# First head of the retention stage: keys scaled ahead of the input tile's square, tiles squared and normed one chunk earlier

### What does this kernel compute?

```python
def hybrid_layer(x, ret_state0, pos, norm_mix_g, w_in, ...):
    xn = rms_norm(x, norm_mix_g)          # every input tile is squared, normed, transposed
    z = xn @ w_in
    q, k, v, g, gu, gv, a_ret, a_gm = jnp.split(z, SPLIT_IDX, axis=-1)
    q = rotary(q.reshape(B, T, RET_HEADS, RET_DK), pos)
    k = rotary(k.reshape(B, T, RET_HEADS, RET_DK), pos) * (RET_DK ** -0.5)
    ...
    o, new_state = retention(q, k, v, ret_state0)
    ...

def step(state, qkv):                     # retention: per head, 16 chunks of 128 tokens
    qc, kc, vc = qkv
    scores = jnp.einsum('bthd,bshd->bhts', qc, kc) * intra_decay[None]
    o = (jnp.einsum('bhts,bshv->bthv', scores, vc)
         + jnp.einsum('bthd,bhdv->bthv', qc, state) * q_decay)
    new_state = chunk_decay * state + jnp.einsum('bthd,bthv->bhdv', kc * k_decay, vc)
    return new_state, o
```

### Which lines change?

In head 0, ScalarE scales the keys of a chunk (`kdt`) first and squares an input tile behind that, where it squared one ahead of it; the tile is that of one chunk later (c + 8 in step c). VectorE norms tile c + 8 behind the gating of chunk c, where it normed tile c + 7 ahead of the state update. GpSimd's `rstd` follows the new numbering. The transposes, copies and loads of input tiles keep their places.

```diff
@@ ScalarE, ahead of the loop
         x_square(6)
+        x_square(7)
         for n in range(N):
...
             eng.activation(out=kdt[n % 2], in_=bfbank(6)[:, 0:256], func=AF.Copy, scale=cst[:, 132 + h:133 + h]).then_inc(kd_ok, 1)
+            if h == 0 and c + XAHEAD + 1 < NT:
+                x_square(c + XAHEAD + 1)
             if c == 1 and h > 0:
                 o_copy_s(h - 1)
             if n + 1 < N:
...
-            if n == 0:
-                x_square(7)
             eng.activation(out=sq, in_=PS[:, 6, :], func=AF.Square, scale=DV ** -0.5, accum_out=stat[:, 4 + n % 4:5 + n % 4]).then_inc(o_sq, 1)
...
                 eng.copy(out=Sb, in_=S).then_inc(sb_ok, 1)
-            if h == 0 and c + XAHEAD + 1 < NT:
-                x_square(c + XAHEAD + 1)
@@ VectorE
             if n == 0:
                 x_norm(5)
                 x_norm(6)
-            if h == 0 and c + XAHEAD < NT:
-                x_norm(c + XAHEAD)
+                x_norm(7)
...
             STT(out=go[n % 2], in0=PS[:, 6, :], scalar=stat[:, 4 + n % 4:5 + n % 4], in1=sg[n % 3], op0=ALU.mult, op1=ALU.mult).then_inc(go_ok, 1)
+            if h == 0 and c + XAHEAD + 1 < NT:
+                x_norm(c + XAHEAD + 1)
@@ GpSimd
-        for i in range(XAHEAD):
+        for i in range(XAHEAD + 1):
             rstd(i, trow(i), i % 4, eps0, x_sq, x_ve, x_rs)
...
-            if h == 0 and c + XAHEAD < NT:
-                i = c + XAHEAD
+            if h == 0 and c + XAHEAD + 1 < NT:
+                i = c + XAHEAD + 1
                 rstd(i, trow(i), i % 4, eps0, x_sq, x_ve, x_rs)
```

### What did one profiled run look like?

How to read it: one execution, slowest core, us unless ns; L and a number is a source line. 1 busy time by engine, 2 the same in 40 slices (tenths; PEclk the granted TensorE clock), 3 DMA queues, 4 the chain that set the end, 5 groups by cost and what they waited for, 6 DMA issues and landing times.

```text
span 1506.3 us, 23678 instructions; the slowest of 8 cores (1497.6 to 1506.3 us)
## 1 busy us (share of the span) xinstructions
PE 1454.6 (97%) x8110; PEld 738.7 (49%) x8110; DVE 705.6 (47%) x854; ACT 523.0 (35%) x921; POOL 217.2 (14%) x443
## 2 busy tenths in 40 slices
PE   5799999999999999999999999999999999999997
PEld 4344444444444445555555555455544555455543
DVE  2566667766767762111266744463234222322256
ACT  3476465555555561111344411254100111011122
POOL 2222121222212210000233300111000000000011
PEclk9899999999999999999999999999999999999999
DMA  9499689869967978060410353334162133030013
GB/s 202 120 243 206 176 180 224 197 184 197 233 195 187 212 207 141 1 85 1 58 29 1 57 87 56 75 136 71 22 91 28 30 56 40 17 57 1 0 73 154
DMA packets 136853, 163.07 MB, mean 108 GB/s; under 512 B 39264, under 2 KB 94944, under 8 KB 136736
## 3 DMA queue, kind: packets, MB, share of 16 engines
q1 hardware_dynamic: 85248, 114.89, 26.7%
q0 software_dynamic: 51488, 46.66, 22.9%
HBM read 155.63 MB, written 44.17 MB: 133 GB/s over the span
## 4 chain that ended last, share of the span: by engine, by line
PE 87%; DVE 4%; DMA 3%; ACT 3%; issue 2%; POOL 1%; DVEq 0%; ACTq 0%; POOLq 0%
PE PS L313 12%; PE PS L712 11%; PE PS L697 10%; PE PS L701 10%; PE PS L385 7%; PE PS L306 7%; PE PS L653 4%; PE PS L607 4%; PE PS L616 4%; PE PS L373 4%; PE PS L560 3%; PE PS L574 3%; DMA W<-w_in 3%; PE PS L479 2%; PE PS L473 1%
## 5 line engine op out<-in xcount | busy, mean ns | idle before, releaser
L313 PE MATMUL PS<-W,XT 128*128 128x512 bf16 (+1 forms) x1088 | 260.5, 383 | 6.5 <-DMA W<-w_in 5.5
L984 ACT ACTIVATE TM<-PS 128x384 f32<-128x384 f32 (+2 forms) x110 | 56.6, 515 | 346.2 <-PE PS L697 284.8
L1306 DVE TENSOR_TENSOR MT<-PS,TM 128x384 bf16<-128x384 f32 (+2 forms) x110 | 64.6, 588 | 238.7 <-PE PS L701 235.1
L697 PE MATMUL PS<-XT,W 128*128 128x384 bf16 (+2 forms) x880 | 171.5, 338 | 0.3 <-ACT XT L972 0.3
L701 PE MATMUL PS<-XT,W 128*128 128x384 bf16 (+2 forms) x880 | 171.5, 338 | 0.0
L712 PE MATMUL PS<-W,MT 128*128 128x512 bf16 (+1 forms) x748 | 162.3, 379 | 0.0
L313 PEld LDWEIGHTS PS<-W,XT 128*128 128x128 bf16 (+1 forms) x1088 | 100.4, 98 | 123.7 <-issue 18.3
L306 PE MATMUL PS<-XT,W 128*128 128x384 bf16 (+2 forms) x640 | 119.9, 341 | 3.4 <-DVE MT L1044 2.1
L701 PEld LDWEIGHTS PS<-XT,W 128*128 128x128 bf16 x880 | 86.1, 98 | 67.4
L697 PEld LDWEIGHTS PS<-XT,W 128*128 128x128 bf16 x880 | 85.9, 98 | 67.5 <-issue 0.7
L385 PE MATMUL PS<-GT,W 128*128 128x384 bf16 (+2 forms) x640 | 118.2, 338 | 0.0
(11 more groups left out here) (124 smaller groups left out, 1876.6 us busy)
## 6 DMA issues: line engine op xcount, KB each, us to landing
MT<-st_in SPq DMA_DIRECT2D x64, 512.0 KB, 5.5
rss<-MT SPq DMA_DIRECT2D x64, 512.0 KB, 4.0
W<-w_in POOLq DMA_DIRECT2D x16, 1024.0 KB, 13.2
W<-w_ffn_in POOLq DMA_DIRECT2D x10, 1024.0 KB, 14.2
GT<-xp SPq DMA_DIRECT2D x16, 512.0 KB, 12.5
TM<-xp SPq DMA_DIRECT2D x16, 512.0 KB, 3.5
yp<-TM SPq DMA_DIRECT2D x16, 512.0 KB, 2.6
TM<-cs SPq DMA_DIRECT2D x12, 384.0 KB, 5.1
```

Source lines behind the costliest of these rows:

```text
L313: ins = eng.matmul(PS[0:e - a, bank, :], XT[:, kc, a:e], w[:, kc, :], start=(kc == 0), stop=(kc == 7))
L697: ins = eng.matmul(PS[:, pr[0], 0:e - a], w[:, kc, (fl % 4) * 128:(fl % 4 + 1) * 128], XT[:, kc, a:e], start=(kc == 0), stop=(kc == 7))
L1306: TT(out=MT[:, un[2], a:e], in0=PS[:, pr[1], 0:e - a], in1=SL[gi % 3][:, 0:e - a], op=ALU.mult).then_inc(f_done, 1)
```

### How fast was the old version?

| | before |
|---|---|
| time, median of 3 runs | 1509.03 us (from 1506.26) |
| span of the profiled execution, slowest core | 1506.3 us (cores 1497.6 to 1506.3) |
| PE busy | 1454.6 us (97%) |
| DVE busy | 705.6 us (47%) |
| ACT busy | 523.0 us (35%) |
| POOL busy | 217.2 us (14%) |
| 66.5 to 144.9 us, the stretch of chunks 1 to 8 of head 0 | PE busy 71.35, DVE 56.47, ACT 55.44 us of 78.40; granted clock 1.00 |

### What was predicted before the run?

TensorE's idle time in chunks 1 to 8 of head 0, about 7 us, was the bound. Gains of 6.8 us less 1, 0.5 and 1 us gave net 4 to 4.5 us, hence 1505 us, range 1500 to 1511 us.

### Did it help?

New time over old: 0.9978, so close to no change.

| | before | with the change |
|---|---|---|
| time, median | 1507.39 us (16 runs) | 1504.38 us (16 runs) |
| ratio to before, 95% interval | | 0.9978 (0.997 to 0.9986) |
| span of the profiled execution, slowest core | 1506.3 us | 1500.8 us |
| mean of the eight cores' spans in it | 1502.4 us | 1496.0 us |

The kernel is about 3 us faster, 0.2%. Each profile is one execution, and that of the change was the fastest of its sixteen, so its spans flatter the change; a table behind the experiments has the spans over more executions. Timed as the other runs are, the profiled executions took 1507.85 us (before) and 1502.35 us; the spans are those of the slowest core, core 6 before and core 3 with the change. Executions in which the cores of one die ran at a lower clock are left out of the ratio, but not of the medians.

What follows compares the result with a forecast made beforehand.

Steps and rivals of the forecast that it cites:

- a gain of 4 to 4.5 us: Whole kernel: net gain after three costs are taken from 6.8 us, about 0.3%.
- The gain: TensorE, chunks 1 to 8 of head 0: waits for scaled keys (4.1 us) and norm (2.7 us) go, 6.8 us together.
- the two waits in the trace: TensorE, head 0: output product waits nine times for scaled keys, 4.1 us; transposes three times for the norm, 2.7 us.
- The ceiling of about 7 us: Chunks 1 to 8 of head 0: TensorE busy 71.35 of 78.40 us, so a better order returns no more.
- The norm between gating and rotation: VectorE: the 1.28 us norm delays the next chunk's mask and may hold TensorE's state product; 1 us allowed.
- Chunk 0 was to cost 0.5 us: Chunk 0: square of tile 8 stands ahead of the output's square and the first tiles' copies; 0.5 us lost.
- Late input tiles: ScalarE: squares wait 2 to 3 us for loads in one or two chunks, holding output's square and gating; 1 us allowed.
- The rival of stops in most chunks: ScalarE stops for late tiles in most chunks, passing 2 us each to TensorE; ends near 1514 us; no separate chance given.

### Why the prediction's time was met and its terms were not

Forecast were 1505 us and a gain of 4 to 4.5 us; measured were 1504.38 us and 3.0 us (ratio 0.9978, interval 0.997 to 0.9986). That the time was met within 0.6 us is in part luck. The forecast was built on 1509.03 us for the kernel before, which measured 1507.39 us here, and a gain put too small stood against late loads put too small.

A chunk is the time from one scores product of TensorE to the next; in the kernel before, chunks 1 to 9 of head 0 took 78.2 us together on every core. The main cause of the measured gain is that TensorE no longer waits in each of these chunks for ScalarE's scaled keys, nor, in the three chunks without a query or key projection, for the norm of an input tile. On the core that no transfer disturbs they take 70.7 us. For this both halves are needed: with the keys put first alone they take 76.1 us, and with squares and norms one chunk ahead alone, the square still in front of the keys, 77.9 us. In the whole kernel's time only the first half stands clear: with the keys first alone it took 0.9982 of before (0.9972 to 0.9992), which can't be told from the 0.9978 of the whole change, and with the other half alone 1.0017. The rest of what the change could bring, 2.3 us of those chunks on the mean of the cores and 5.5 us on the slowest, went to input tiles that had not landed and, on one core, to a lower clock behind such a stop.

- **The gain was put at 6.8 us, from the two waits in the trace (nine of 0.46 us, three of 0.9 us). It was undersized.** A chunk with a projection became 0.62 us shorter, not 0.46, and one without it 1.69 us, not 1.37. A row counts a wait from the end of the last matmul, but matmuls overlap: without a wait the output product starts before the value projection ahead of it has ended. From the start of the one to the start of the other it took 2.34 us before (93.92 to 96.26 us) and 1.72 us with the change (83.78 to 85.50 us, where the projection's row ends at 85.67), which are the 0.62 us. Nine times 0.62 and three times 1.07 make 8.8 us. The ceiling of about 7 us, taken from TensorE's busy time of 71.35 in 78.40 us, fails in the same way: the undisturbed core gained 7.5 us, and its busy time for the same nine chunks is 69.6 us.
- **The norm between gating and rotation was put at 1 us. It cost 1.2 us, all in chunk 1**: 8.90 us with the keys first alone, 10.09 us with the whole change. The gating of chunk 0 starts at 63.27 us, only 2.2 us ahead of the scores of chunk 1; in the next chunk it starts 4.0 us ahead of the scores that follow. So the norm's 1.2 us fall on the mask of chunk 1 in full: it starts 2.55 us behind the scores, against 1.35 us with the keys first alone, and the output product waits 0.7 us for it and the state product 0.2 us for the sample state. In the other chunks the slack held.
- **Chunk 0 was to cost 0.5 us. The mean of the cores did rise by 0.5 us, from 16.1 to 16.6, but not in the way forecast.** Chunk 0 took 15.3 us on three cores and 15.7 on one, against 15.7 us on six cores before; on four cores it took 17.7 to 18.0 us, and before 17.4 us on two. On cores 5 and 7 of either kernel, four of these long ones, the granted clock fell to 0.50 to 0.55 in the lowest 2 us of the chunk; on cores 0 and 4 of either it stayed at 1.00. On the mean of the cores all of head 0 fell from 146.1 to 140.6 us: chunks 1 to 9 gained 5.2 us, chunk 12 gained 0.9 us, since fewer cores lost clock there, and chunk 0 lost 0.5 us. No run shows that the change caused these two clock shares.
- **Late input tiles were put at 1 us for the whole. This is the step that failed most.** The mechanism was the right one, with input tile 11, on one core, wanted at about 85 us and landing at 86.5 us. But the stop came on seven of eight cores, of 1.3 to 4.4 us, and the slack between the output's square and TensorE took none of it. Chunks 3 and 4 together took 17.3 us on the core without a stop; on six of the seven others they were longer by the stop itself, within 0.02 us (by 1.80 us for a stop of 1.78 us, by 4.37 us for 4.36), and on the seventh, whose clock fell behind it, by 4.0 us for a stop of 2.4 us. With each load issued one step earlier, no core stopped for a tile, and the kernel took 0.9964 of before. The rival of stops in most chunks did not come: beside tile 11 only three more tiles stopped ScalarE, on two cores, for 1.3 us at most.
- **What the prediction did not see** is that the tile is only the first of several transfers in the queue. With the loads earlier, the gating of chunk 3 waited up to 3.3 us for the DMA transpose of an earlier output; with a third buffer there, the sample state came up to 3.2 us late. In the profiled executions the mean of chunks 1 to 9 hardly moved, from 73.0 to 72.4 and 72.6 us; over all executions that the ratios count, the mean of the cores' spans fell from 1498.0 to 1495.9 and 1495.2 us, so part of the gain was kept.

The likely reason for all three is the same crowded stretch; no run took other transfers out of it. The windows of core 0 with the change (us, then busy us and instructions of each engine; the last three columns are the granted clock, the DMA engines' busy share and GB/s):

```profile
50.00:65.00 15.00, 11.20 (x82) 6.05 (x80) 6.89 (x7) 8.83 (x17) 4.73 (x8) 1.00 0.11 35
75.00:90.00 15.00, 15.00 (x92) 7.22 (x91) 8.54 (x11) 11.77 (x21) 3.63 (x10) 1.00 1.22 241
```

From 50 to 65 us the DMA engines are idle for the most part, and a transpose of the gated output issued at 64.10 us lands in 2.6 us; from 75 to 90 us they are full, and the one issued at 77.24 us takes 10.9. GpSimd issues the loads of the query and key weights of head 1 at 71 us, and SyncE tiles, states, transposes and stores beside them. The Trainium skill, page "DMA: Bandwidth & Descriptors", section "Issuing engines are not separate DMA queues", says that transfers started by the scalar, sync or gpsimd engine run on the same 16 DMA engines and interleave; the trace agrees, as a transpose of the same size takes 10.9 us and not 2.6 with the others in flight.

A stop for a tile holds what stands behind it in ScalarE's queue: on one core the 1.78 us for tile 11 made the square of the output late, the gating on VectorE waited 2.00 us for its root, and norm, rotation and mask behind it let TensorE wait 1.31 us in the next chunk. The Trainium skill, page "Perfetto Trace Analysis", section "Tensor Engine Instruction (MATMUL, LD_WEIGHTS)", calls ScalarE, VectorE and GpSimd strictly first in, first out; the trace agrees.

The kernel's time fell by 3.0 us, while the mean of these chunks fell by 5.2 us and the mean span of the profiled cores by 6.4 us. Of the 6.4 us, 5.5 are head 0 and 0.8 are cores that began their first scores sooner in this one execution; they begin at 41 to 51 us in both kernels, as their first weights and tiles land. Over all executions that the ratio counts, the mean of the cores' spans fell by 4.9 us and the slowest core's by 3.8 us. The time is that of the slowest core, which keeps less of the gain than the mean. Whether late starters are also the ones held stays open: with the change the core that began first (41.27 us) had 70.7 us for chunks 1 to 9, and the two that began last (50.15 and 50.47 us) had 72.5 and 74.7 us, but with a third buffer for the gated output and the loads unchanged the core that began last (52.45 us) had 72.6 us, and one that began at 43.73 us had 74.6.

### What carries over to other kernels?

When work in an in-order queue is moved forward, look up when its operand lands and not only when its engine is free: here the tile's load had 9.0 us from its issue to the square (76.00 to 84.95 us) and took 10.5 us to land. Move the load by as much, and in a stretch where the DMA engines are full expect the next transfer to take over, so count what must land per chunk before pricing any one wait. Price a wait of TensorE from start to start of its matmuls and not by the idle time in its row.

### What did the runs show that was not expected?

A stop of TensorE can cost twice. On core 4 with the change the output product of chunk 4 waited 1.91 us for the mask, and right behind it the clock fell. Its windows (last three columns as above):

```profile
92.00:94.00 2.00, 2.00 (x14) 0.94 (x13) 2.00 (x3) 2.00 (x4) 0.00 (x0) 1.00 0.68 204
94.00:96.00 2.00, 0.60 (x3) 0.10 (x1) 1.83 (x4) 1.39 (x3) 0.80 (x2) 1.00 1.08 418
96.00:98.00 2.00, 1.28 (x5) 0.52 (x6) 1.38 (x2) 0.54 (x2) 0.41 (x1) 0.88 0.72 240
98.00:100.00 2.00, 2.00 (x8) 0.88 (x7) 1.21 (x2) 1.08 (x3) 1.33 (x3) 0.50 0.77 264
100.00:102.00 2.00, 2.00 (x11) 1.09 (x10) 1.87 (x3) 0.00 (x0) 0.00 (x0) 0.77 0.67 162
```

TensorE was busy for 0.60 of the 2 us from 94 us on; then the granted clock is 0.50, which is the 1.2 GHz level, and back at 1.00 from 102 us on. The sixteen matmuls of the projection behind it took 4.04 us, against 2.76 us on core 0, and the chunk 12.72 us. On core 3 a longer wait, 2.29 us in the same place, left the clock at 1.00 and the chunk at 11.62 us. Against the 8.7 us of an undisturbed chunk the wait of 2.29 us cost 2.9 us, and the shorter one of 1.91 us cost 4.0.

The end of chunk 11 shows the same in the kernel before, with a stop that is equal everywhere: the scores wait 1.71 or 1.72 us for the rotation on all sixteen cores of the two profiles. Chunk 12 behind it takes 8.3 us where the clock stays and about 10 us where it falls. Two stretches of 4 us (last three columns as above), first of core 0 before (about 10 us) and then of core 6 with the change (8.3 us):

```profile
160.00:164.00 4.00, 4.00 (x13) 1.47 (x11) 1.48 (x2) 1.06 (x2) 0.00 (x0) 0.57 0.86 241
160.00:164.00 4.00, 4.00 (x24) 2.15 (x22) 2.86 (x3) 1.57 (x3) 1.35 (x3) 1.00 0.79 257
```

By the chunk's length it fell on seven of eight cores before and on three with the change; what decides it, the profiles don't show.
